# Memory rows normalized in the projection's last group, keys and values made at the head of the mixers' stage

**Profile.** The page is one execution under the profiler, slowest core; times in us unless marked ns, Lnnn a source line. Parts: engine busy times, 40 slices in busy tenths (PEclk is TensorE's granted clock), DMA queues, the critical chain, the costliest instruction groups (busy, mean ns, idle before and its releaser), DMA issues.

```text
span 4857.1 us, 98739 instructions
## 1 busy us (share of the span) xinstructions
PE 4650.3 (96%) x31230; PEld 4329.1 (89%) x31231; DVE 2935.0 (60%) x5403; ACT 2108.1 (43%) x3853; POOL 473.2 (10%) x455
## 2 busy tenths in 40 slices
PE   7999999999699899989699999999999999999997
PEld 6888888888477678878699999999999999999997
DVE  6555565555488644355566766676666666565654
ACT  4222221221377531222355556555555555555553
POOL 3000000000132100012100001001010110101000
PEclk8999999999799999999799999999999999999999
DMA  5333343232344443444466777676675767665654
GB/s 189 108 118 102 129 145 116 96 110 86 140 160 160 156 155 133 160 152 140 147 210 206 224 216 213 194 214 207 193 210 178 227 182 216 180 209 173 205 165 113
DMA packets 573959, 806.10 MB, mean 166 GB/s; under 512 B 51216, under 2 KB 516624, under 8 KB 566800
## 3 DMA queue, kind: packets, MB, share of 16 engines
q1 hardware_dynamic: 548032, 718.01, 44.9%
q0 software_dynamic: 25808, 86.59, 7.5%
HBM read 650.25 MB, written 154.21 MB: 166 GB/s over the span
## 4 chain that ended last, share of the span: by engine, by line
PE 50%; DMA 0%; SPq 0%; issue 0%; ACT 0%; DVE 0%; POOLq 0%; ACTq 0%; DVEq 0%
PE e_acc L2623 16%; PE e_acc L2621 16%; PE e_acc L2622 16%; PE e_xT L2589 2%; PE e_yp L2598 1%; DMA out<-e_ys,e_rec_out 0%; DMA e_raw<-in_w_up 0%; DVE e_xlo L2500 0%; POOLq L2189 0%; SPq L2296 0%; ACT e_ys L2426 0%; SPq L2245 0%; ACT e_xhi L2400 0%; ACT e_whi L2394 0%; SPq L2307 0%
## 5 line engine op out<-in xcount | busy, mean ns | idle before, releaser
L2494 DVE TENSOR_TENSOR e_wlo<-e_raw,e_whi 128x512 fp32r<-128x512 f32 x1552 | 1052.8, 686 | 548.6 <-ACT e_whi L2394 532.2
L2621 PE MATMUL e_acc<-e_xhi,e_whi 128*128 128x272 f32 (+6 forms) x4096 | 1181.7, 289 | 2.6 <-DVEq L2549 2.6
L2623 PE MATMUL e_acc<-e_xlo,e_whi 128*128 128x272 f32 (+6 forms) x4096 | 1177.9, 288 | 0.0
L2622 PE MATMUL e_acc<-e_xhi,e_wlo 128*128 128x272 f32 (+6 forms) x4096 | 1176.5, 287 | 0.0
L2394 ACT CAST e_whi<-e_raw 128x512 fp32r<-128x512 f32 x1552 | 952.7, 648 | 198.4 <-DMA e_raw<-in_w_up 151.4
L2621 PEld LDWEIGHTS e_acc<-e_xhi,e_whi 128*128 128x128 f32 x4096 | 773.8, 189 | 3.2 <-issue 3.0
L2622 PEld LDWEIGHTS e_acc<-e_xhi,e_wlo 128*128 128x128 f32 x4096 | 774.9, 189 | 0.0
L2623 PEld LDWEIGHTS e_acc<-e_xlo,e_whi 128*128 128x128 f32 x4096 | 773.2, 189 | 0.0
L606 PE MATMUL p_acc<-p_hi,a_hi 128*128 128x464 f32 x1792 | 670.2, 374 | 6.9 <-DVE p_lo L508 6.9
L608 PE MATMUL p_acc<-p_hi,a_lo 128*128 128x464 f32 x1792 | 669.1, 373 | 0.0
L607 PE MATMUL p_acc<-p_lo,a_hi 128*128 128x464 f32 x1792 | 666.6, 372 | 0.0
(11 more groups left out here) (331 smaller groups left out, 6244.7 us busy)
## 6 DMA issues: line engine op xcount, KB each, us to landing
e_raw<-in_w_up SPq DMA_DIRECT2D x1040, 256.0 KB, 3.1
e_raw<-in_w_down SPq DMA_DIRECT2D x512, 256.0 KB, 5.0
p_raw<-in_w_in SPq DMA_DIRECT2D x64, 928.0 KB, 4.8
z<-p_z SPq DMA_DIRECT2D x32, 928.0 KB, 4.0
z<-p_u SPq DMA_DIRECT2D x32, 928.0 KB, 3.9
b_gates<-z SPq DMA_DIRECT2D x16, 1536.0 KB, 7.0
oT<-x_oT SPq DMA_DIRECT2D x16, 1024.0 KB, 9.7
b_raw<-oT SPq DMA_DIRECT2D x16, 1024.0 KB, 9.4
```

The lines of the kernel that those rows point to most:

```text
L2494: dve.tensor_tensor(held(w_lo, u), loaded(u), held(w_hi, u).bitcast(F32), ALU.subtract).then_inc(lo_made.sem, 1)
L2621: pe.matmul(out, whi, hi[:, k, 0:width], start=k == 0, stop=False)
L2622: pe.matmul(out, wlo, hi[:, k, 0:width], start=False, stop=False)
L2623: mm = pe.matmul(out, whi, lo[:, k, 0:width], start=False, stop=k == KD - 1)
```

**Old kernel.**

| what | value |
|---|---|
| median of three runs | 4861.09 us (4859.9 to 4861.9) |
| profiled execution, its own time | 4859.36 us |
| span in the profile | 4857.1 us |
| TensorE matmul busy | 4650.3 us (96%) |
| VectorE busy | 2935.0 us (60%) |
| ScalarE busy | 2108.1 us (43%) |
| 1212 to 1257 us: TensorE busy, granted clock | 27.54 us, 0.77 |
| 1257 to 1292 us: TensorE busy, granted clock | 12.86 us, 0.70 |
| 1292 to 1310 us: TensorE busy, granted clock | 14.11 us, 0.59 |

**Computes.**

```python
h = rms_norm(x, mix_norm_w[l])
z = h @ w_in[l]
sq, sk, sv, rq, rk, rv, rg, mq, zg = split_cols(z, IN_SIZES)
...
m = rms_norm(mem, mem_norm_w[l])
mk, mv = split_cols(m @ w_mem_kv[l], (MEM_W, MEM_W))
M = mem.shape[1]
mq = rms_norm(mq.reshape(B, S, MEM_HEADS, MEM_HEAD_DIM), mem_q_norm_w[l])
mk = rms_norm(mk.reshape(B, M, MEM_HEADS, MEM_HEAD_DIM), mem_k_norm_w[l])
mv = mv.reshape(B, M, MEM_HEADS, MEM_HEAD_DIM)
o_mem = memory_attention(mq, mk, mv)
```

**Patch.**

`prepare_memory` is gone as a stage. A class `Memory` places the rows, the gain and a scratch row at the bottom of `a_hi`, over the operands of the first two products. In the last group SyncE loads rows and gain there, ScalarE squares and roots behind product 4, and VectorE normalizes behind product 5. The waits for the stores of z move from the end of the projection to SyncE's program in `mix_tokens`, ahead of the load of tile 2. Transposes, projection, key norm and the final turn of the keys become part of `prepare` of the first tile. Cut to its core:

```diff
+class Memory:
+    ROWS = MEM_LEN // P
+    def __init__(self, nc, sems, bottom):
+        self.bottom = bottom
+        self.h, self.w, self.sq = (nc.alloc_sbuf_tensor_at(f"m_{name}", [P, rows, D], F32, offset=bottom + first * D * 4)
+                                   for name, first, rows in (("h", 0, self.ROWS), ("w", self.ROWS, 1), ("sq", self.ROWS + 1, 1)))
...
+    def load(self, sp, io):
+        sp.dma_start(self.h[:], io["mem"].rearrange("(m p) d -> p m d", p=P)).then_inc(self.loaded.sem, 16)
+        sp.dma_start(self.w[:, 0, :], io["mem_norm_w"].to_broadcast([P, D])).then_inc(self.loaded.sem, 16)
+    def wait_written(self, eng):
+        for n, out in enumerate(self.z_out):
+            eng.wait_ge(out.sem, out.after((N_PAIRS if n < 2 else SWEEPS * N_PAIRS) - 1))
...
@@ project_inputs, sync
+                if not more:
+                    sp.wait_ge(summed.sem, summed.after(LAST, PAIRS_IN * 2))
+                    memory.load(sp, io)
...
-            for o in u_out:
-                sp.wait_ge(o.sem, o.after(N_PAIRS - 1))
-            sp.wait_ge(u3_out.sem, u3_out.after(LAST))
-            sp.wait_ge(z_out.sem, z_out.after(LAST))
@@ project_inputs, scalar
+            def root_memory():
+                act.preload_act_table(ACT.Sqrt)
+                act.wait_ge(memory.loaded.sem, 32)
+                for m in range(Memory.ROWS):
+                    act.wait_ge(m_squared.sem, m)
+                    act.activation(memory.sq[:, 0, :], memory.h[:, m, :], ACT.Square, accum_out=m_ss[:, m:m + 1]).then_inc(m_squared.sem, 1)
+                act.wait_ge(m_squared.sem, Memory.ROWS)
+                act.activation(m_ss[:], m_ss[:], ACT.Sqrt, scale=1.0 / D, bias=eps[:, 0:1]).then_inc(m_rooted.sem, 1)
...
+                    if fixed and g == LAST and j == 4:
+                        root_memory()
@@ project_inputs, vector
+            def normalize_memory():
+                dve.wait_ge(m_rooted.sem, 1)
+                dve.reciprocal(m_ss[:], m_ss[:]).then_inc(m_inverted.sem, 1)
+                dve.wait_ge(m_inverted.sem, 1)
+                for m in range(Memory.ROWS):
+                    dve.scalar_tensor_tensor(out=memory.h[:, m, :], in0=memory.h[:, m, :], scalar=m_ss[:, m:m + 1],
+                                             in1=memory.w[:, 0, :], op0=ALU.mult, op1=ALU.mult).then_inc(m_normed.sem, 1)
...
+                    if fixed and g == LAST and j == 5:
+                        normalize_memory()
...
@@ mix_tokens, sync
+            load_memory_weights(0)
+            load_memory_weights(1)
             load(Tile(0, 0))
+            sp.dma_start(kw[:], io["mem_k_norm_w"].rearrange("a (p o) -> (a p) o", o=1)).then_inc(kw_in.sem, 16)
             for dst, src in loads:
                 sp.dma_start(dst, src).then_inc(consts_in.sem, 16)
+            load_memory_weights(2)
+            load_memory_weights(3)
...
             load(Tile(0, 1))
             load_window_values(Tile(0, 0))
             load_values(Tile(0, 1))
+            memory.wait_written(sp)
             reload(Tile(0, 0))
@@ mix_tokens, scalar
             def prepare(a):
+                for n in range(2):
+                    act.wait_ge(h_turned.sem, 1)
+                    act.copy(hT[:, 0, n * 512:(n + 1) * 512], h_ps[0][n][:]).then_inc(hT_made.sem, 1)
                 square(a)
-                open_gate(a)
+                act.wait_ge(consts_in.sem, 16 * CONSTS)
+                act.wait_ge(prepared.sem, PREPARED)
                 take_memory_queries(a)
                 take_queries(a)
                 take_key(a)
+                act.wait_ge(keyed.sem, 1)
+                for m in range(ROWS):
+                    for h in range(MEM_H):
+                        cols = slice(h * MEM_D, (h + 1) * MEM_D)
+                        act.activation(ksq[:, cols], kv_ps[m][:, cols], ACT.Square,
+                                       accum_out=kroot[:, m * MEM_H + h:m * MEM_H + h + 1]).then_inc(k_squared.sem, 1)
+                    act.wait_ge(k_squared.sem, (m + 1) * MEM_H)
+                act.activation(kroot[:], kroot[:], ACT.Sqrt, scale=1.0 / MEM_D, bias=eps[:, 0:1]).then_inc(k_rooted.sem, 1)
+                act.preload_act_table(ACT.Exp)
+                open_gate(a)
...
-            act.preload_act_table(ACT.Exp)
-            act.wait_ge(consts_in.sem, 16 * CONSTS)
-            act.wait_ge(prepared.sem, PREPARED)
             pipelined(act, prepare, step)
@@ mix_tokens, vector (its wait for the constants ahead of prepare stays)
             def prepare(a):
+                for n in range(2):
+                    dve.wait_ge(h_turned.sem, 2)
+                    dve.tensor_copy(hT[:, 1, n * 512:(n + 1) * 512], h_ps[1][n][:]).then_inc(hT_made.sem, 1)
                 sum_squares(a)
                 invert_roots(a, None)
                 normalize_key(a)
-                memory_tops(a)
                 rotate_queries(a)
                 rotate_keys(a)
+                dve.wait_ge(kw_in.sem, 16)
+                dve.tensor_scalar(kws[:], kw[:], float(MEM_D) ** -0.5, None, ALU.mult).then_inc(kw_scaled.sem, 1)
+                dve.wait_ge(k_rooted.sem, 1)
+                dve.reciprocal(kroot[:], kroot[:]).then_inc(k_inverted.sem, 1)
+                dve.wait_ge(k_inverted.sem, 1)
+                for m in range(ROWS):
+                    dve.tensor_tensor(heads(mk[:, m, :], MEM_H), heads(kv_ps[m][:, 0:MW], MEM_H),
+                                      col(kroot[:, m * MEM_H:(m + 1) * MEM_H], MEM_D), ALU.mult).then_inc(k_normed.sem, 1)
+                dve.wait_ge(kw_scaled.sem, 1)
+                for m in range(ROWS):
+                    dve.tensor_copy(mv[:, m, :], kv_ps[m][:, MW:2 * MW]).then_inc(memory_made.sem, 1)
+                for m in range(ROWS):
+                    dve.wait_ge(k_turned.sem, m + 1)
+                    dve.tensor_scalar(mkT[:, :, m * P:(m + 1) * P], heads(T[m].ps[:], MEM_H), kws[:, 0:1], None,
+                                      ALU.mult).then_inc(memory_made.sem, 1)
+                memory_tops(a)
                 make_gate(a)
@@ mix_tokens, tensor
             def prepare(a):
-                turn_memory_queries(a)
-                turn_queries(a)
+                for m in range(ROWS):
+                    for k in range(KD):
+                        mm = pe.transpose(h_ps[m][k // 4][:, k % 4 * P:(k % 4 + 1) * P], memory.h[:, m, k * P:(k + 1) * P],
+                                          ident[:])
+                    mm.then_inc(h_turned.sem, 1)
+                pe.wait_ge(hT_made.sem, 2 * ROWS)
+                for k in range(KD):
+                    pe.wait_ge(w_in[k // 2].sem, 16)
+                    for m in range(ROWS):
+                        for n in range(2):
+                            mm = pe.matmul(kv_ps[m][:, n * MW:(n + 1) * MW], hT[:, m, k * P:(k + 1) * P],
+                                           wkv[:, k, n * MW:(n + 1) * MW], start=k == 0, stop=k == KD - 1)
+                    if k == KD - 3:
+                        turn_memory_queries(a)
+                    if k == KD - 2:
+                        turn_queries(a)
+                        turn_key(a)
+                mm.then_inc(keyed.sem, 1)
+                for m in range(ROWS):
+                    pe.wait_ge(k_normed.sem, m + 1)
+                    for h in range(MEM_H):
+                        mm = pe.transpose(T[m].ps[:, h * P:(h + 1) * P], mk[:, m, h * MEM_D:(h + 1) * MEM_D], ident[:])
+                    mm.then_inc(k_turned.sem, 1)
+                pe.wait_ge(memory_made.sem, 2 * ROWS)
                 memory_scores(a)
-                turn_key(a)
```

More of the change, by code:

```diff
@@ L55 @@
 PAD = P
+SBUF_END = 229344
 class Signal:
@@ L134 @@
 B11, B12, B21, B22 = range(4)
+class Memory:
[4 more added lines that the diff above has]
+                                   for name, first, rows in (("h", 0, self.ROWS), ("w", self.ROWS, 1), ("sq", self.ROWS + 1, 1)))
+        self.loaded = Signal(sems, nc, "m_loaded", 32)
+        self.z_out = [Signal(sems, nc, name, per, 1) for name, per in (
+            ("p_u_out0", 16), ("p_u_out1", 16), ("p_u3_out", 16), ("p_z_out", 32))]
+    def load(self, sp, io):
[4 more added lines that the diff above has]
+            eng.wait_ge(out.sem, out.after((N_PAIRS if n < 2 else SWEEPS * N_PAIRS) - 1))
 class EarlyWeights:
@@ L337, in three_pass, with project_inputs @@
     return mm
-def project_inputs(nc, io, a_hi, a_lo, a_raw, weights):
+def project_inputs(nc, io, a_hi, a_lo, a_raw, weights, eps, memory):
     W = HALF_K * P
@@ L353, in project_inputs @@
         zs = c.enter_context(nc.sbuf_tensor("p_z", [P, PAIRS_IN, G], F32))
+        m_ss = c.enter_context(nc.sbuf_tensor("p_m_ss", [P, Memory.ROWS], F32))
         acc = [[c.enter_context(nc.psum_tensor(f"p_acc{i}{q}", [P, 512], F32)) for q in range(PAIRS_IN)] for i in range(2)]
@@ L360, in project_inputs @@
         added = Signal(io["sems"], nc, "p_added", ADDED[-1] * PAIRS_IN, 1)
```

(68 more changed lines are left out.)

**Estimate beforehand.** The serial chain to the first tile's memory scores was taken to bound the kernel: scores 16.4 us earlier and 3 us in the mixers, 4861.1 - 16.4 - 3 = 4841.7 us. Forecast 4841.5 us, range 4836 to 4847.

**Outcome.** Run time stayed within half a per cent, down by 0.17%.

The changed kernel takes 4852.85 us (median of 22 runs) against 4860.81 us before (22 runs): ratio 0.9983, 95% interval 0.9978 to 0.9989, so 8.0 us less (4860.81 - 4852.85). That is a real gain, but one of 0.17%, and the time lies outside the predicted range of 4836 to 4847 us. The profiled execution took 4857.51 us (span 4855.5 us). Twenty-one of the single runs lie between 4846.6 and 4859.75 us, wider than before (4857.87 to 4864.48 us). One more run of the changed kernel took 6664.34 us, at a mean granted clock of 0.649 where the others had 0.977 to 0.981; the ratio leaves it out, and the median without it is 4852.70 us.

A forecast was written before the change was run, and what follows sets the result against it.

The forecast's parts named there:

- matmuls start near 1228.3: Mixers' start: after VectorE's copies behind the constants at 1226 us, four small operations and two copies, memory matmuls start near 1228.3 us.
- constants at 1226 us: Mixers' start, first issue near 1212.1 us: constants took 11.8 us before; two weight pieces and a gain ahead add about 2 us.
- The norm inside the projection's last products: Projection's last two products: the memory rows' load, squares and norm disappear behind them, where ScalarE and VectorE are mostly idle.
- Matmuls with the tile's turns between them: Memory matmuls: 29.4 us as before, plus 2.5 us for a cold TensorE and 1.7 us for the tile's transposes, ending at 1261.9.
- finished keys: Behind the memory matmuls: squares of both blocks, twice 1.2 us, then 4.4 us from root to finished keys, at 1268.7 us.
- The scores: First tile's memory scores, behind the finished keys: at most 3.3 us, ending at 1272.0 us, 16.4 us earlier than before.
- a warmer TensorE and finished rotations: Mixers' first steps: they find TensorE warmer and rotations already done, which gains 3 us.
- The strongest rival: Memory matmuls: all 64 at the lower clock, about 0.86 us each, add 25 us; kernel about 4867 us; called unlikely.

**Why the prediction was wrong.**

The forecast was 4841.5 us, a gain of 19 us, with a chance of 0.94 for more than 0.2%; the kernel took 4852.85 us, 8.0 us less than before. The direction was right, and so was the idea: a separate stage for the memory rows went, and the first tile's memory scores came earlier. The path up to the first memory matmul was wrong: it left out one wait and the bytes of 2 MB of weights. In the sum, counted on one trace of each kernel, constants 5.1 us later than forecast, 3.6 us more from there to the first matmul, 0.5 us more for the scores and 1.8 us less gained in the mixers make 11.0 us; matmuls 1.8 us shorter than forecast gave some back. So 19.4 us became 10.1 us at the end of the mixers, and 8.0 us in the medians.

**The main cause of the small gain.** Before, two stretches of mostly waiting stood one behind the other: 17.3 us from the memory stage's first transfer to its first matmul, and 13.3 us at the start of the mixers' stage up to its first turned queries, most of it for constants (the mixers' small fixed tensors: masks, decays, norm gains). After the change there is one, but of 24.9 us, because the memory matmuls, which need no constants, stand behind the constants, and the constants behind 2 MB of weights. So 30.6 us became 24.9 us: 5.7 us. With 3.5 us at the boundary, where SyncE no longer waits for the last stores, this is the 8.9 us by which the scores came earlier (78.1 to 69.2 us from the projection's last store); the remaining terms come to 0.3 us the other way. The 3.5 us are a sum on the path and not a price: with that wait alone put back, the way from the last store to the scores was 68.0 us, no longer than without it, and the kernel took 4855.9 us. With the turn and copy of the memory rows taken out from behind the constants, the 24.9 us fell to 5.9 us, the way from the last store to the scores to 50.0 us, and the kernel took 4837.1 us.

**One step that failed: "matmuls start near 1228.3", 2.3 us behind the constants.** It let only VectorE's two copies wait for the constants and took the turns (TensorE's transposes of the memory rows) as done by then. But TensorE waits for the same constants just ahead of its pipeline, in a line that the diff doesn't touch, and the turns had been moved behind it. Measured: 5.9 us from constants to first matmul. With TensorE's wait alone moved behind its turns it was 2.1 us, and the kernel took 4849.25 us.

**The other, and the larger: constants at 1226 us, 14 us behind the stage's first issue.** The step gave three more transfers ahead of them about 2 us. That is what their issuing took (1.10 and 0.71 us in the trace of the changed kernel), and it leaves nothing for the bytes in them. Measured: 19.0 us. With the weights issued behind the constants it was 13.0 us and the kernel took 4845.4 us. So 2 MB ahead in the queue cost 6.0 us; at the roughly 400 GB/s that most slices of the transfer view show there, 2.1 MB are an estimated 5.2 us. The Trainium skill says in "DMA: Bandwidth & Descriptors", section "Queues, rings and completion order", that each DMA engine takes its queue's descriptors in ring order. The traces agree: 10.7 us from issue to landing of the last constant with the weights ahead, 6.1 us without.

**What held.** The norm inside the projection's last products was free: 2.6 us of VectorE between two groups of adds, with the last add again waiting 1.89 us for TensorE. Matmuls with the tile's turns between them were put at 33.6 us and took 31.8; that is no close test, as the same instructions took 28.7 to 31.6 us in the other four traces with the change. From the last of them to finished keys 6.8 us were forecast and measured. The scores took 3.8 us, not 3.3.

**What was given too much.** 3 us were expected from a warmer TensorE and finished rotations in the mixers' first steps; 1.2 us came (411.6 us against 410.4 from the first look at the scores to the next stage). The granted clock in the 18 us behind the scores was 0.69 instead of 0.62 before: higher, but not full. In the 10 us ahead TensorE had been busy for 5.0.

**The strongest rival** named, memory matmuls at the low clock throughout, did not happen: from 1250.81 to 1270.81 us the granted clock was 1.00, the upper of its two levels, 2.4 GHz.

**Open.** Not all that a trace shows as gained by the end of the mixers reaches the end. The kernel with the freed turns is 29.2 us ahead there and 23.6 us in the median; the changed kernel 10.1 and 8.0 us. In the five traces with the change up to 2.2 us of the lead are lost before the experts' stage begins, and 2.2 to 7.3 us in it, though the work there is the same. From the first to the last of its matmuls it took 2442.4 us in the profiled execution before, and 2444.6 to 2449.7 us in the five with the change. The 2449.7 us are those of the changed kernel, at 4857.51 us one of its slower executions: TensorE was idle for 4.3 us of them, against 0.05 us before, and busy for 3.1 us longer. One such stall, as a piece of the chain that ended last (start us, us, what) and, behind it, TensorE's wait for VectorE:

```profile
4072.23 15.55 DMA e_raw<-in_w_up
...
4089.74 0.40 PE L2631 MATMUL e_acc<-e_xhi,e_whi 128*128 128x288 f32 x1 [1.87 <-DVE e_lin L2520]
```

Why these kernels stall there is not shown, with one trace of each. Whether the instruction streams or the transfers' timing make these kernels vary more (4846.6 to 4859.75 us against 4857.87 to 4864.48 us) wasn't tried.

**What to carry to other kernels.**

When work moves to the head of another stage, list for each engine every wait that already stands ahead of the new place, also those outside the diff: the moved work inherits them all. Count the bytes that a new transfer puts ahead of others in the same queue, not only its issue time. Where two waits are merged into one, the new one can be longer than either: here 17.3 and 13.3 us became one of 24.9 us. Work that does not need what is waited for belongs ahead of the wait.

**What the runs showed of the hardware.**

- With the stage's first transfer 3.6 us later, the memory matmuls took 3.1 us less (28.7 against 31.8 us for the same instructions); the granted clock stood at 0.82 instead of 0.68 in the 20 us slice in which they begin, and was lower later on, 0.70 against 0.83. The other three traces with the change show 30.3, 30.9 and 31.6 us. So a difference of up to 3 us in this one stretch proves nothing alone.
- A wait for stores to land, which moved the stage's first transfer by 3.6 us, moved the landing of the constants by only 1.9 us.
- Issuing the last constant's transfer took 0.97 us with 2 MB of weights issued ahead of it, and 0.58 us with the weights behind it.
